# A padded weight stream, grain 74 in two halves, packed last pieces and a result cut at column 352

## The chip, the cores and the metric

The kernel runs on the 8 cores of one Trainium2 chip. All cores run the same program on their own data and send nothing to each other. The time of a run is the device time of the slowest core, in microseconds (us). The number to beat is the median of three runs, 255.11 us (254.84 to 255.76). The profiled execution is one more run of the same kernel.

## What is computed

One decoder block in float32, for 512 tokens of width 1024:

```python
x = x + 0.5 * swiglu(rmsnorm(x, ffn1_norm), w_gate, w_up, w_down)   # D_FF = 2816
p = rmsnorm(x, mix_norm) @ w_in                                     # -> u (512) | v (512) | z (512)
y_a = gelu(u) * (causal_W_s @ rmsnorm_per_head(gelu(v)) + b_s)      # 8 heads, chunks of 128 tokens
y_b = (causal pooling of z over 2, 4, 8, 16 tokens - z) @ w_pool * pool_scale
x = x + concat(y_a, y_b) @ w_out
x = x + 0.5 * swiglu(rmsnorm(x, ffn2_norm), w_gate, w_up, w_down)   # a second set of weights
out = rmsnorm(x, final_norm)
```

Nearly all the bytes are weights: two feed-forward layers of 3 x 1024 x 2816 numbers each, and the two projections of the mixer.

## The kernel before

**Work split.** Each core owns 64 tokens and also computes the 64 tokens before them through the first layer, since the mixer looks back. So each core reads every weight once. There is no sharing between the cores: each has its own copy of the weights in its own input tensor `in_stream`.

**The stream.** The host lays all the weights out in the order of use, as 76 grains (`plan_stream`, `STREAM`). A grain is 128 partitions by 2048 float32, so 8 KB for each partition and 1 MB in all. In memory the rows of a grain lie back to back: row p+1 starts 8192 bytes after row p, and the next grain follows without a gap. Grains 0 to 32 are the first feed-forward layer, 33 to 42 the mixer, 43 to 64 the gate and up weights of the second layer, and 65 to 75 its down weights. `LAST` is 75.

**Who loads.** SyncE (SP) issues all the grains, one DMA each, in order (`load`, L230). They go into a ring of 19 slots, `w_raw`. Before it issues grain n, SP waits until grain n-19 has been used (`w_used`, L232) and until grain n-3 has landed whole (`loaded(n - AHEAD)`, L234). So three grains are on their way at a time. Three small tensors are loaded between grains 19 and 20 (L243 to L245). Two of them, `in_pool` and `in_spatial`, have rows of 2 KB that lie back to back.

**The last grain.** Grain 75 is in `PIECED`. It is loaded as four pieces by four DMAs (L239). Piece i is columns 512i to 512i+511 of every row: 2 KB of each partition, with 8 KB from one partition's part to the next in memory. Each piece has its own semaphore.

**Who uses.** TensorE (PE) takes the grains in order. In the last layer's down product (`down_own`, L338) a grain is two blocks b of 128 rows, and each block has two halves q of the output. For each of the four (b, q) pairs of a grain, `arrived(n, 4 * i)` is called and then `pair` runs two matmuls (L312) with 256 columns. Each float32 matmul is two records in the trace, so one grain is 16 records. `arrived` waits for the whole grain ahead of the first pair, or, for grain 75, for piece i//4 ahead of each pair.

**The end.** When the sum for output half q is complete (`out_done`), ScalarE (ACT) squares and sums it out of PSUM (L474). VectorE (DVE) multiplies both halves by the final gain into `x_gained` (L693). TensorE adds the sums over the partitions (L460), DVE forms the mean (L550), GpSimd (POOL) raises it to the power -1/2 (L703), and `x_gained` is scaled by the result: columns 0 to 255 by DVE (L697, the record stands at L538) and columns 256 to 511 by ACT (L521). SP stores the first part (L249) and ACT's queue the second (L524). The program ends when both stores have landed (L251).

Of the kernel before, what the change touches and what calls it, by code (L numbers as in the profile page):

```python
# [7 lines left out]
ACT = mybir.ActivationFunctionType  # L8
# [3 lines left out]
P = 128  # L12
# [14 lines left out]
BANK = 512  # L27
GRAIN = 2048
BLOCKS = GRAIN // P
RING = 19  # L30
PIECES = 4
CHUNKS = FB // 2
HALO = 16
ZT = OWN + HALO
MIXER_LOADS = 20

GU_BANK, DOWN_BANK = (0, 1), (2, 3)
SUM_BANK, SPREAD_BANK = 4, 5
# [21 lines left out]
N_GRAINS = len(STREAM)  # L60
LAST = N_GRAINS - 1

PACED, AHEAD = 3, 3
AT = {what: n for n, what in enumerate(STREAM)}
PIECED = {LAST}


def build_block(nc: bass.Bass, x_t, stream, columns, pool_w, spatial_w, row_pair, out):
    with ExitStack() as ctx:  # L69
        def sb(name, shape, dt=F32):  # L70
            return ctx.enter_context(nc.sbuf_tensor(name, shape, dt))

        def sem(name):
            return ctx.enter_context(nc.semaphore(name))

        w_raw = sb("w_raw", [P, RING, GRAIN])
# [6 lines left out]
        x_gained = sb("x_gained", [P, BANK])  # L83
# [23 lines left out]
        r = sb("r", [P, 4])  # L107
# [16 lines left out]
        flat = hidden[:, :, :].rearrange("p b t -> p (b t)")  # L124
# [19 lines left out]
        spatial_loaded = sem("spatial_loaded")  # L144
        rows_loaded = sem("rows_loaded")
        w_loaded = [sem(f"w_loaded{s}") for s in range(RING)]
        piece_loaded = {(n, i): sem(f"piece_loaded{n}_{i}") for n in PIECED for i in range(PIECES)}
        half_set = sem("half_set")
        ones_set = sem("ones_set")
        ident_set = sem("ident_set")  # L150
# [43 lines left out]
        gained_ready = sem("gained_ready")  # L194
        out_ready = [sem(f"out_ready{h}") for h in range(2)]
        out_stored = [sem(f"out_stored{h}") for h in range(2)]

        def used(*what):
            return w_used, AT[what] + 1
# [5 lines left out]
        def wide_used(c):  # L205

            return used("gate_up", 1, min(4 * c + 3, FB - 1))

        def quarter(q):
            return slice(q * 2 * P, (q + 1) * 2 * P)  # L210

        def loaded(n):

            return w_loaded[n % RING], 16 * sum(m % RING == n % RING and m not in PIECED for m in range(n + 1))

# [3 lines left out]
        def span(n, lo, width):  # L219
            return w_raw[:, n % RING, lo:lo + width]  # L220

        def piece(i):
            return slice(i * BANK, (i + 1) * BANK)

        half = KD // 2
        block = ctx.enter_context(nc.Block())

        @block.sync
        def _(sp):
            def load(n, pieces=range(PIECES)):  # L230
                if n >= RING:
                    sp.wait_ge(w_used, n - RING + 1)  # L232
                if n >= PACED:
                    sp.wait_ge(*loaded(n - AHEAD))  # L234
                if n not in PIECED:
                    sp.dma_start(w_raw[:, n % RING, :], stream[n]).then_inc(w_loaded[n % RING], 16)
                    return
                for i in pieces:
                    sp.dma_start(w_raw[:, n % RING, piece(i)], stream[n, :, piece(i)]).then_inc(piece_loaded[n, i], 16)  # L239

            for n in range(MIXER_LOADS):
                load(n)
            sp.dma_start(w_pool[:, :], pool_w).then_inc(pool_loaded, 16)  # L243
            sp.dma_start(w_spatial[:, :], spatial_w).then_inc(spatial_loaded, 16)
            sp.dma_start(pair_row[:, :], row_pair).then_inc(rows_loaded, 16)  # L245
            for n in range(MIXER_LOADS, N_GRAINS):
                load(n)
            sp.wait_ge(out_ready[0], 1)
            sp.dma_start(out[:, quarter(0)], x_gained[:, quarter(0)]).then_inc(out_stored[0], 16)  # L249
            for h in range(2):  # L250
                sp.wait_ge(out_stored[h], 16)  # L251

        @block.tensor
        def _(pe):
            HALVES = (slice(0, OWN), slice(OWN, P))

            def arrived(n, i):

                if n in PIECED:
                    if i % 4 == 0:  # L260
                        pe.wait_ge(piece_loaded[n, i // 4], 16)
                elif i == 0:
                    pe.wait_ge(*loaded(n))

# [108 lines left out]
            for k in range(KD):  # L373
                n, i = AT["v", k // 4], k % 4
# [14 lines left out]
            for c in range(PAIRS):  # L389
                for k in range(KD):  # L390
                    i = KD * c + k
                    n = AT["z", i // BLOCKS]
# [5 lines left out]
            for k in range(KD):  # L398
                n, i = AT["u", k // 4], k % 4
# [26 lines left out]
            for at_g, g in enumerate((2, 3, 0, 1)):  # L426
                pe.wait_ge(*((yb_ready, 1) if g >= 2 else (ya_ready, 1)))
                n = AT["out", g]
# [5 lines left out]
                if at_g == 1:  # L434

                    for k in range(KD):
                        c = k % half
# [26 lines left out]
        @block.scalar  # L464
        def _(act):
            def warm_up(at, function):
                nc.scalar.activation(warm[:, at:at + 1], minus_half[:, 0:1], function)

            def squares(cut, n):

                nc.scalar.activation(square[:, cut, :], x_win[:, cut, :], ACT.Square).then_inc(squared, n)  # L471

            def square_own(x, dst, at):
                nc.scalar.activation(square[:, dst, :].rearrange("p k t -> p (k t)"), x, ACT.Square,  # L474
                                     accum_out=sums[:, at:at + 1]).then_inc(squared, 1)

            for h in range(2):
                act.dma_start(x_win[:, h * half:(h + 1) * half, :], x_t[:, h * half:(h + 1) * half, :]).then_inc(
                    x_loaded[h], 16)
                if h == 0:  # L480
                    act.dma_start(cols[:, :], columns).then_inc(cols_loaded, 16)
            act.wait_ge(half_set, 1)
            warm_up(0, ACT.Silu)
            for h in range(2):
                act.wait_ge(x_loaded[h], 16)
                squares(slice(h * half, (h + 1) * half), half)
            for g in range(CHUNKS):
                act.wait_ge(gate_ready, g + 1)
                if g >= 2:
                    act.wait_ge(hidden_ready, g - 1)  # L490
                nc.scalar.activation(silu[:, g % 2, :], gate[:, g % 2, :], ACT.Silu).then_inc(silu_ready, 1)  # L491
            for j in range(KD):
                act.wait_ge(xnew_ready, j + 1)
                squares(slice(j, j + 1), 1)
            warm_up(1, ACT.Gelu_apprx_tanh)
            act.wait_ge(*used("v", 1))
            act.wait_ge(r_ready, 2)
            nc.scalar.activation(v_gelu, ps[:, V_BANK, :], ACT.Gelu_apprx_tanh,
                                 scale=r[:, 1:2]).then_inc(vgelu_ready, 1)
            act.wait_ge(vgelu_ready, 1)  # L500
            nc.scalar.activation(v_square, v_gelu, ACT.Square).then_inc(vsquare_ready, 1)
            act.wait_ge(*used("u", 1))
            act.wait_ge(rdup_ready, 1)
            nc.scalar.activation(u_gelu, ps[:, U_BANK, 0:2 * P], ACT.Gelu_apprx_tanh,
                                 scale=r_dup[:, 0:1]).then_inc(ugelu_ready, 1)
            warm_up(2, ACT.Silu)
            act.wait_ge(x2_ready, 1)
            square_own(x_own[:, :], slice(0, half), 0)
            act.wait_ge(r_ready, 3)
            for c, (_, width) in enumerate(WIDE):  # L510
                act.wait_ge(*wide_used(c))
                if c >= 2:
                    act.wait_ge(hown_ready, c - 1)
                nc.scalar.activation(gated[OWN:, c % 2, 0:width], ps[0:OWN, GU_BANK[c % 2], 0:width], ACT.Silu,  # L514
                                     scale=r[0:OWN, 2:3]).then_inc(silu_ready, 1)
            for q in range(2):
                act.wait_ge(out_done[q], 1)
                square_own(ps[:, OUT_BANK[q], 0:2 * P], slice(2 * q, 2 * q + 2), 1 + q)
            act.wait_ge(gained_ready, 2)
            act.wait_ge(r_ready, 4)  # L520
            nc.scalar.activation(x_gained[:, quarter(1)], x_gained[:, quarter(1)], ACT.Copy,  # L521
                                 scale=r[:, 3:4]).then_inc(out_ready[1], 1)
            act.wait_ge(out_ready[1], 1)
            act.dma_start(out[:, quarter(1)], x_gained[:, quarter(1)]).then_inc(out_stored[1], 16)  # L524

        @block.vector
        def _(dve):
# [9 lines left out]
            def scale(dst, a, column):  # L537
                return nc.vector.tensor_scalar(dst, a, column, None, ALU.mult)  # L538
# [155 lines left out]
                    gained_ready, 1)  # L694
            mean(3)
            dve.wait_ge(r_ready, 4)
            scale(x_gained[:, quarter(0)], x_gained[:, quarter(0)], r[:, 3:4]).then_inc(out_ready[0], 1)  # L697

        @block.gpsimd
        def _(pool):  # L700
# [105 lines left out]
```

## Time and profile before

| | us |
|---|---|
| median of 3 runs | 255.11 (254.84 to 255.76) |
| the profiled execution | 254.98 |
| its span, slowest core (core 2) | 253.3 |
| its spans, all cores | 250.3 to 253.3 |
| PE busy | 222.8 (88% of the span) |
| DVE, ACT, POOL busy | 36.5, 20.6, 5.8 |
| moved by DMA | 81.27 MB, mean 321 GB/s |

Times in the rows are counted from the span's start on the core shown, which is core 2 unless the row says otherwise. "DMA share" is the mean busy share of the core's 16 DMA engines, and GB/s what they moved. "Idle before" is the time that the engine stood still just before an instruction, and the arrow names what ended it. PEclk is the granted clock of TensorE as a share of full speed. The 1.7 us between the span and the execution's time lie outside the first and last instruction.

### The profile page before, as it was taken

How to read it: one execution, taken by the hardware profiler on the slowest of the kernel's cores; microseconds unless marked ns; L12 is line 12 of the kernel's file. 1: busy time of each engine (PE TensorE's matmuls, PEld its weight loads, DVE VectorE, ACT ScalarE, POOL GpSimd, SP SyncE). 2: the span in 40 equal slices, each digit the busy share in tenths (PEclk: the TensorE clock that was granted, in tenths of full speed). 3: DMA queues.
4: the chain of work that ended last, by engine and by line, in shares of the span. 5: the costliest groups of instructions: out<-in, count | busy, mean ns of one | idle time of the engine just before them, and what ended most of it. 6: DMA issues, size and time to landing. Idle time of an engine off the chain costs nothing.

```text
span 253.3 us, 3787 instructions; the slowest of 8 cores (250.3 to 253.3 us)
## 1 busy us (share of the span) xinstructions
PE 222.8 (88%) x1688; PEld 176.0 (69%) x1688; DVE 36.5 (14%) x98; ACT 20.6 (8%) x43; POOL 5.8 (2%) x15
## 2 busy tenths in 40 slices
PE   0069999999999999999999999997999999876663
PEld 0059999999999999799999859652333334444442
DVE  0020111100111111211112102602011111100002
ACT  2000000000000000000000220301010111000002
POOL 1001000000010000000000002000000000000000
PEclk9999999999999999989999999999999999999999
DMA  6999999999999999999999999999999999999971
GB/s 141 291 343 336 335 356 336 342 342 331 333 345 336 339 320 314 343 342 338 339 344 335 345 347 339 333 348 333 295 301 340 345 298 344 351 351 336 349 258 41
DMA packets 12404, 81.27 MB, mean 321 GB/s; under 512 B 1506, under 2 KB 1762, under 8 KB 2788
## 3 DMA queue, kind: packets, MB, share of 16 engines
q1 hardware_dynamic: 11812, 80.36, 95.0%
q10 hardware_dynamic: 576, 0.67, 1.1%
q8 instruction: 13, 0.21, 0.3%
q14 instruction: 3, 0.02, 0.0%
HBM read 80.77 MB, written 0.26 MB: 320 GB/s over the span
## 4 chain that ended last, share of the span: by engine, by line
PE 65%; issue 26%; DMA 6%; DVE 1%; ACTq 0%; POOLq 0%; POOL 0%; ACT 0%
PE ps L289 32%; PE ps L302 16%; PE ps L312 7%; DMA x_win<-in_x 6%; PE ps L394 3%; PE ps L377 3%; PE ps L267 1%; PE ps L368 1%; PE ps L438 0%; PE ps L407 0%; DVE x_own L673 0%; DVE xm L529 0%; PE ps L442 0%; PE ps L415 0%; POOLq L69 0%
## 5 line engine op out<-in xcount | busy, mean ns | idle before, releaser
L289 PE MATMUL ps<-xm,w_raw 128*128 128x128 f32 x704 | 82.4, 281 | 15.0 <-DVE xm L538 15.0
L289 PEld LDWEIGHTS ps<-xm,w_raw 128*128 128x128 f32 x704 | 81.7, 197 | 15.3 <-issue 13.6
L312 PE MATMUL ps<-w_raw,xm 128*64 128x512 f32 (+1 forms) x224 | 43.0, 535 | 1.3 <-DVE xm L529 0.8
L302 PE MATMUL ps<-hidden,w_raw 128*128 128x128 f32 x352 | 42.7, 283 | 0.0
L302 PEld LDWEIGHTS ps<-hidden,w_raw 128*128 128x128 f32 x352 | 41.6, 198 | 0.8 <-issue 0.8
L312 PEld LDWEIGHTS ps<-w_raw,xm 128*64 128x64 f32 x224 | 15.4, 137 | 24.2 <-issue 20.0
L312 PE MATMUL ps<-w_raw,hidden 128*64 128x256 f32 x176 | 21.2, 383 | 8.2 <-DMA w_raw<-in_stream 7.8
L312 PEld LDWEIGHTS ps<-w_raw,hidden 128*64 128x64 f32 x176 | 13.6, 136 | 15.2 <-issue 11.9
L529 DVE TENSOR_TENSOR gated<-ps,r_wide 128x256 f32<-128x256 f32 x11 | 4.7, 425 | 57.9 <-PE ps L289 57.7
L491 ACT ACTIVATE gated<-gated 128x256 f32<-128x256 f32 x11 | 4.6, 416 | 77.9 <-DVE gated L529 77.9
L535 DVE SCALAR_TENSOR_TENSOR h_own<-ps,half_r,gated 64x512 f32<-64x512 f32 (+1 forms) x6 | 4.3, 710 | 27.9 <-ACT gated L514 27.9
L471 ACT ACTIVATE square<-x_win 128x128 f32<-128x128 f32 (+1 forms) x10 | 3.7, 374 | 54.5 <-DVE x_win L532 42.0
L312 PE MATMUL ps<-w_raw,y_t 128*64 128x512 f32 x32 | 7.7, 597 | 0.0
L580 DVE SCALAR_TENSOR_TENSOR scratch<-ps,r_wide 128x128 f32<-128x128 f32 x8 | 2.3, 292 | 35.1 <-PE ps L302 35.1
L394 PE MATMUL ps<-xm,w_raw 128*128 128x80 f32 x64 | 7.4, 276 | 0.0
L377 PE MATMUL ps<-w_raw,xm 128*128 128x512 f32 x16 | 7.3, 602 | 0.0
L394 PEld LDWEIGHTS ps<-xm,w_raw 128*128 128x128 f32 x64 | 7.2, 192 | 0.0
L514 ACT ACTIVATE gated<-ps,r 64x512 f32<-64x512 f32 (+1 forms) x6 | 3.9, 646 | 38.7 <-PE ps L312 29.7
L703 POOL TENSOR_TENSOR r<-means,minus_half 128x1 f32<-128x1 f32 x4 | 2.2, 554 | 190.9 <-DVE means L550 190.9
L538 DVE TENSOR_SCALAR xm<-x_win,cols 128x128 f32<-128x128 f32 x16 | 4.0, 284 | 16.2 <-DMA cols<-in_columns 13.2
L598 DVE COPY hidden<-ps 128x256 f32<-128x256 f32 (+1 forms) x6 | 2.4, 403 | 23.1 <-PE ps L334 22.9
L529 DVE TENSOR_TENSOR hidden<-ps,gated 128x256 f32<-128x256 f32 x11 | 4.7, 425 | 5.3 <-ACT gated L491 5.3
(71 smaller groups left out, 62.2 us busy)
## 6 DMA issues: line engine op xcount, KB each, us to landing
w_raw<-in_stream SPq DMA_DIRECT2D x75, 1024.0 KB, 9.5
w_raw<-in_stream SPq DMA_DIRECT2D x4, 256.0 KB, 7.1
x_win<-in_x ACTq DMA_DIRECT2D x2, 256.0 KB, 12.1
w_pool<-in_pool SPq DMA_DIRECT2D x1, 256.0 KB, 9.6
w_spatial<-in_spatial SPq DMA_DIRECT2D x1, 256.0 KB, 10.5
out_own<-x_gained SPq DMA_DIRECT2D x1, 128.0 KB, 1.8
out_own<-x_gained ACTq DMA_DIRECT2D x1, 128.0 KB, 2.0
cols<-in_columns ACTq DMA_DIRECT2D x1, 16.0 KB, 12.0
```

The lines of the kernel that those rows point to most:

```text
L267: last = nc.tensor.matmul(ps[:, SUM_BANK, 0:1], square[:, k, :], ones[:, 0:1], start=k == 0, stop=k == KD - 1)
L289: last = nc.tensor.matmul(ps[:, GU_BANK[g % 2], cut], block_of(n, KD * side + k), xm[:, k, :], start=k == 0, stop=k == KD - 1)
L302: last = nc.tensor.matmul(ps[:, DOWN_BANK[j % 2], 0:P], block_of(n, i % BLOCKS), hidden[:, b, :], start=b == 0, stop=b == FB - 1)
L312: made = nc.tensor.matmul(ps[rows, bank, 0:width], stat, span(n, lo + e * apart, width), start=first, stop=last)
L377: last = nc.tensor.matmul(ps[:, V_BANK, :], xm[:, k, :], span(n, i * BANK, BANK), start=k == 0, stop=k == KD - 1)
L394: last = nc.tensor.matmul(ps[:, Z_BANK, c * ZT:(c + 1) * ZT], block_of(n, i % BLOCKS), xm[:, k, P - ZT:], start=k == 0, stop=k == KD - 1)
L471: nc.scalar.activation(square[:, cut, :], x_win[:, cut, :], ACT.Square).then_inc(squared, n)
L491: nc.scalar.activation(silu[:, g % 2, :], gate[:, g % 2, :], ACT.Silu).then_inc(silu_ready, 1)
L514: nc.scalar.activation(gated[OWN:, c % 2, 0:width], ps[0:OWN, GU_BANK[c % 2], 0:width], ACT.Silu, scale=r[0:OWN, 2:3]).then_inc(silu_ready, 1)
L529: return nc.vector.tensor_tensor(dst, a, b, ALU.mult)
L535: return nc.vector.scalar_tensor_tensor(out=dst, in0=a, scalar=scalar, in1=b, op0=op0, op1=op1)
L538: return nc.vector.tensor_scalar(dst, a, column, None, ALU.mult)
```

## The change

The stream tensor gets rows of `PITCH` = 2048 + 128 numbers, so 8704 bytes from one row to the next. A load takes the first 2048 numbers of each row, so the transfer has the same 128 rows of 8192 bytes, and 512 bytes behind each are not read. A grain now takes 1,114,112 bytes of memory instead of 1,048,576.

Grain 74 is loaded as two pieces of 1024 columns and grain 75 as four pieces of 512. In both, the host writes each piece as one contiguous stretch of memory: piece i is 128 rows of 4 KB or 2 KB back to back. PE waits for half 0 ahead of the first pair of grain 74 and for half 1 ahead of the third.

At the end DVE scales columns 0 to 351 and ACT columns 352 to 511, and the two stores are cut at the same column. DVE now also waits for `gained_ready` 2, which its own two multiplies raise.

```diff
-PIECES = 4
+PITCH = GRAIN + P
+SHARE = 352
-PIECED = {LAST}
+PIECED = {LAST - 1: 2, LAST: 4}
...
-        piece_loaded = {(n, i): sem(f"piece_loaded{n}_{i}") for n in PIECED for i in range(PIECES)}
+        piece_loaded = {(n, i): sem(f"piece_loaded{n}_{i}") for n, pieces in PIECED.items() for i in range(pieces)}
...
-        def piece(i):
-            return slice(i * BANK, (i + 1) * BANK)
+        def packed(n):
+            flat = stream[n].rearrange("p c -> (p c)")[0:P * GRAIN]
+            return flat.rearrange("(i p c) -> i p c", i=PIECED[n], p=P)
...
                 if n not in PIECED:
-                    sp.dma_start(w_raw[:, n % RING, :], stream[n]).then_inc(w_loaded[n % RING], 16)
+                    sp.dma_start(w_raw[:, n % RING, :], stream[n, :, 0:GRAIN]).then_inc(w_loaded[n % RING], 16)
                     return
-                for i in pieces:
-                    sp.dma_start(w_raw[:, n % RING, piece(i)], stream[n, :, piece(i)]).then_inc(piece_loaded[n, i], 16)
+                width = GRAIN // PIECED[n]
+                for i in range(PIECED[n]):
+                    sp.dma_start(w_raw[:, n % RING, i * width:(i + 1) * width], packed(n)[i]).then_inc(
+                        piece_loaded[n, i], 16)
...
             sp.wait_ge(out_ready[0], 1)
-            sp.dma_start(out[:, quarter(0)], x_gained[:, quarter(0)]).then_inc(out_stored[0], 16)
+            sp.dma_start(out[:, 0:SHARE], x_gained[:, 0:SHARE]).then_inc(out_stored[0], 16)
...
                 if n in PIECED:
-                    if i % 4 == 0:
-                        pe.wait_ge(piece_loaded[n, i // 4], 16)
+                    per = BLOCKS // PIECED[n]
+                    if i % per == 0:
+                        pe.wait_ge(piece_loaded[n, i // per], 16)
...
-            nc.scalar.activation(x_gained[:, quarter(1)], x_gained[:, quarter(1)], ACT.Copy,
+            nc.scalar.activation(x_gained[:, SHARE:], x_gained[:, SHARE:], ACT.Copy,
                                  scale=r[:, 3:4]).then_inc(out_ready[1], 1)
             act.wait_ge(out_ready[1], 1)
-            act.dma_start(out[:, quarter(1)], x_gained[:, quarter(1)]).then_inc(out_stored[1], 16)
+            act.dma_start(out[:, SHARE:], x_gained[:, SHARE:]).then_inc(out_stored[1], 16)
...
             dve.wait_ge(r_ready, 4)
-            scale(x_gained[:, quarter(0)], x_gained[:, quarter(0)], r[:, 3:4]).then_inc(out_ready[0], 1)
+            dve.wait_ge(gained_ready, 2)
+            scale(x_gained[:, 0:SHARE], x_gained[:, 0:SHARE], r[:, 3:4]).then_inc(out_ready[0], 1)
...
-    stream = np.empty((N_GRAINS, P, GRAIN), np.float32)
+    padded = np.zeros((N_GRAINS, P, PITCH), np.float32)
+    stream = padded[:, :, 0:GRAIN]
...
+        if n in PIECED:
+            padded[n].reshape(-1)[0:P * GRAIN] = stream[n].reshape(P, PIECED[n], -1).transpose(1, 0, 2).reshape(-1)
```

## Rows read from the trace of the kernel before

**Rows 1.** The page: busy share of the DMA engines and GB/s, 40 slices.
```profile
DMA  6999999999999999999999999999999999999971
GB/s 141 291 343 336 335 356 336 342 342 331 333 345 336 339 320 314 343 342 338 339 344 335 345 347 339 333 348 333 295 301 340 345 298 344 351 351 336 349 258 41
```

**Rows 2.** Waits of SP's own queue: who waited for what, us in total, times, longest.
```profile
SPq L234 <- DMA w_raw<-in_stream: 155.4, 57, 4.4
...
SPq L236 <- PE ps L312: 0.9, 3, 0.4
...
SPq L236 <- PE ps L302: 0.3, 1, 0.3
```

**Rows 3.** Waits of PE, the same columns.
```profile
PE ps L289 <- DVE xm L538: 15.0, 2, 13.7
PE ps L312 <- DMA w_raw<-in_stream: 8.3, 7, 1.9
PE ps L347 <- DMA w_raw<-in_stream: 1.0, 1, 1.0
```

**Rows 4.** Stretches (SP alone): their length, PEclk, DMA share, GB/s.
```profile
20.00:240.00 220.00, 0.99 1.00 336
```

**Rows 5.** The DMA issues: count, KB each, median us from issue to landing.
```profile
w_raw<-in_stream SPq DMA_DIRECT2D x75, 1024.0 KB, 9.5
w_raw<-in_stream SPq DMA_DIRECT2D x4, 256.0 KB, 7.1
out_own<-x_gained SPq DMA_DIRECT2D x1, 128.0 KB, 1.8
out_own<-x_gained ACTq DMA_DIRECT2D x1, 128.0 KB, 2.0
```

**Rows 6.** Timeline of the end: start us, us, engine line, count, idle before.
```profile
238.23 1.96 SPq L239 DMA_DIRECT2D w_raw<-in_stream  x4
...
240.84 1.95 PE L312 MATMUL ps<-w_raw,hidden 128*64 128x256 f32 x16 [0.33 <-DVE hidden L598]
...
244.68 3.67 PE L312 MATMUL ps<-w_raw,hidden 128*64 128x256 f32 x32 [1.90 <-DMA w_raw<-in_stream]
...
249.58 0.55 POOL L703 TENSOR_TENSOR r<-means,minus_half 128x1 f32<-128x1 f32 x1 [66.56 <-DVE means L550]
250.16 0.35 DVE L538 TENSOR_SCALAR x_gained<-x_gained,r 128x256 f32<-128x256 f32 x1 [0.67 <-POOL r L703]
250.22 0.51 ACT L521 ACTIVATE x_gained<-x_gained,r 128x256 f32<-128x256 f32 x1 [1.36 <-POOL r L703]
250.54 0.35 SPq L249 DMA_DIRECT2D out_own<-x_gained  x1
250.76 0.36 ACTq L524 DMA_DIRECT2D out_own<-x_gained  x1
```

**Rows 7.** Stretches of 1 us about the last loads, columns as in 4.
```profile
240.00:241.00 1.00, 1.00 1.10 410
241.00:242.00 1.00, 1.00 1.00 320
242.00:243.00 1.00, 1.00 0.97 213
243.00:244.00 1.00, 1.00 0.90 295
244.00:245.00 1.00, 1.00 1.04 399
```

**Rows 8.** Instructions by line and shape: busy us, mean ns of one.
```profile
L538 DVE TENSOR_SCALAR xm<-x_win,cols 128x128 f32<-128x128 f32 x16 | 4.0, 284 | 16.2 <-DMA cols<-in_columns 13.2 <-DMA x_win<-in_x 2.6
L538 DVE TENSOR_SCALAR x_gained<-x_gained,r 128x256 f32<-128x256 f32 x1 | 0.4, 353 | 0.7 <-POOL r L703 0.7
L471 ACT ACTIVATE square<-x_win 128x128 f32<-128x128 f32 x8 | 2.5, 311 | 42.0 <-DVE x_win L532 42.0
L471 ACT ACTIVATE square<-x_win 128x512 f32<-128x512 f32 x2 | 1.3, 630 | 12.5 <-DMA x_win<-in_x 12.5
L521 ACT ACTIVATE x_gained<-x_gained,r 128x256 f32<-128x256 f32 x1 | 0.5, 508 | 1.4 <-POOL r L703 1.4
```

**Rows 9.** Stretches of 2 us while `in_pool` and `in_spatial` come in, columns as in 4.
```profile
64.00:66.00 2.00, 1.00 1.03 352
66.00:68.00 2.00, 1.00 0.96 320
68.00:70.00 2.00, 1.00 1.02 330
70.00:72.00 2.00, 1.00 0.99 354
72.00:74.00 2.00, 1.00 1.02 348
```

**Rows 10.** Stretches of 10 us, all engines: the slowest and the fastest, PEclk, DMA share, GB/s last.
```profile
90.00:100.00 10.00, 10.00 (x92) 10.00 (x91) 1.28 (x4) 0.83 (x2) 0.00 (x0) 1.00 1.01 322
...
180.00:190.00 10.00, 10.00 (x50) 3.46 (x48) 1.09 (x4) 1.36 (x2) 0.55 (x1) 1.00 1.01 305
...
220.00:230.00 10.00, 7.64 (x69) 4.91 (x67) 0.00 (x0) 0.00 (x0) 0.00 (x0) 1.00 1.01 352
```

**Rows 11.** Another core (core 0) over the last 1 us stretches, columns as in 4.
```profile
241.00:242.00 1.00, 1.00 0.93 217
242.00:243.00 1.00, 1.00 0.98 205
243.00:244.00 1.00, 1.00 0.90 320
```

More of the change, by code:

```diff
@@ L229, in _, with load @@
         def _(sp):
-            def load(n, pieces=range(PIECES)):
+            def load(n):
                 if n >= RING:
@@ L794 @@
         cores.append({
-            "in_x": x_t, "in_stream": stream, "in_columns": columns,
+            "in_x": x_t, "in_stream": padded, "in_columns": columns,
             "in_pool": np.ascontiguousarray(pool_w), "in_spatial": spatial.reshape(P, A_HEADS * OWN),
```

## Prediction

> **What bounds the kernel now.** I read the page's slices first. From the second slice on the 16 DMA engines are busy nine tenths or more, to within a few us of the end [rows 1]. Then the stretch 20 to 240 us: the DMA share is 1.00 and the rate 336 GB/s [rows 4]. The engines never rest, so the time is set by how fast 76 grains come out of memory. Two views check that. SP's queue waits 155.4 us for grains that have not landed, against 0.9 + 0.3 = 1.2 us put down to PE: the ring of 19 slots hardly ever holds a load back, so a faster stream would run on [rows 2]. PE on its side lags in the first layer and the mixer, catches up in the second layer, and there waits for grains: 8.3 + 1.0 = 9.3 us [rows 3]. That number is also the ceiling. PE begins at 17 us and has its own work to do, so a faster stream can take away these 9.3 us and no more. The other 15.0 us of waiting are the start, for the first inputs, which no grain decides.
>
> The end is read from the timeline. PE finishes grain 73 at 242.79, then stands idle for 1.90 us until grain 74 has landed, and runs grains 74 and 75 in one go, 244.68 to 248.35 [rows 6]. After it the tail: square sums, mean, power, scaling, two stores. It takes from 248.35 to the end of the span at 253.3, some 4.9 us, with no weight load left.
>
> The sum is made against the profiled execution, 254.98 us, whose span is 253.3 on core 2. It lies 0.13 us under the median of the runs.
>
> **Part 1: grain 74 in halves.** The work of a grain in this layer is 3.67 / 2 = 1.84 us, so 0.92 us for a half and 0.46 us for a piece of grain 75 [rows 6]. Before, nothing of grain 74 starts until all of it is there, at 244.6. A grain of 1 MB takes 1.05 MB / 336 GB/s = 3.12 us [rows 4], so the first half should land some 1.5 us ahead of the second, near 243.1. PE is free then (from 242.79) and does it inside its old 1.90 us of idleness. The second half lands at 244.6, is done by 245.5, and now the pieces of grain 75 decide. The four are issued over 1.96 us from 238.23 and land 7.1 us (median) after issue: the last, issued at about 239.8, lands near 246.9 to 247.0 [rows 5, 6]. Its 0.46 us of work ends the PE at about 247.5 instead of 248.35. That is 0.8 us gained on core 2, and the next thing that is late is the last piece, not grain 74. Where grain 75 is late anyway the gain shrinks: the bound from below is 0 (the last piece lands at 247.8 or later), from above 0.92 us, the half that is moved. Added work: one more DMA on SP's queue, some 0.5 us (1.96 / 4) of issue. SP waits for landings most of the time, three grains are in flight, and so it hides; without that cover it would delay grain 75 by 0.5 us. I take 0.8, since core 2 is the slowest and it is core 2's row that I read.
>
> **Part 2: contiguous pieces.** While the 2 KB parts at 8 KB steps come in, the engines stay busy but move little: 213 GB/s at a share of 0.97 on core 2 [rows 7], 217 and 205 GB/s on core 0 [rows 11]. When the 2 KB rows of `in_pool` and `in_spatial`, which lie back to back, are under way, the rate is (352 + 320 + 330 + 354 + 348) / 5 = 341 GB/s [rows 9]. So it isn't the 2 KB that is slow but where the parts lie, all at the same place of an 8 KB step. On core 2 the shortfall from 242 to 244 is (341 - 213) + (341 - 295) = 174 GB/s times 1 us, 0.17 MB, which at 341 GB/s is 0.5 us. Part of it is regained at once, as 399 GB/s in the next stretch shows. The bounds are 0 and 0.7 us; I take 0.4 us, near the shortfall and less what is regained. It brings forward the landing of both grain 74 and the last piece, and so comes on top of part 1.
>
> **Part 3: the cut at column 352.** DVE: 128 columns take 284 ns, 256 take 353 [rows 8], so 0.54 ns a column, and 96 more cost 0.05 us: it ends at 250.56. ACT: from 128 to 512 columns 311 to 630 ns, 0.83 ns a column [rows 8], so 96 fewer take 0.08 us off its 0.51. ACT's store is then issued at 250.68 instead of 250.76. The store of ACT is the one that lands last: 250.76 + 2.0 against 250.54 + 1.8 [rows 5, 6]. It carries 80 KB instead of 128, and SP's 176 KB. The two share the engines, so of the shorter transfer only a part counts, say 0.07 us. Together 0.15 us. Bounds: 0 (SP's longer store becomes the last, at 250.59 + 1.8 + 0.15 = 252.5, still before 252.7) and 0.3. The added wait of DVE for its own two multiplies costs nothing: they are over before POOL's power, which takes 0.55 us, is done [rows 6], and nothing is queued behind that last instruction.
>
> **Part 4: the padded rows.** The number of transfers, rows and bytes stays: 74 grains as 128 rows of 8192 bytes. What moves is where the rows begin. Before, every row of every grain starts at the same place of an 8 KB step; after it they start at 16 different places, 512 bytes apart. The trace has no such load, so its price is bounded. From above: the fastest 10 us show 352 GB/s against 336 [rows 4, 10]. Over the 230 us in which grains land that would be 230 x (1 - 336/352) = 10.5 us, and PE's 9.3 us cut it. From below: 322 GB/s is a slow stretch in which PE and its clock were undisturbed [rows 10], 230 x (336/322 - 1) = 10 us lost; 305 GB/s stands there once too. The nearest rows are those of part 2. They show that the start within the 8 KB matters (213 against 341), but for reads that cover only a quarter of the step; a full row covers all of it, whatever its start, so most of that penalty can't be there. What can be there is the difference between 336 and the 341 GB/s of the stretch in which packed small rows are mixed in. I take two thirds of this, 1.0%, or 2.3 us.
>
> The Trainium skill (DMA: Bandwidth & Descriptors, section "Latency and other measured facts") has a row on the row pitch in HBM: large powers of two slow a copy, from 214 to 207 GB/s at 512 KiB and more above that, a pad of 4 KiB restores the rate and one of 192 B does not. Here the pitch is 8 KB, and this trace shows no loss that could be pinned to it; 512 bytes is much nearer to the pad that failed. By that rule the term would be 0, and the time that of the first rival.
>
> **Sum.** 254.98 - 0.8 - 0.4 - 0.15 - 2.3 = 251.3 us.
>
> **Rivals.**
> 1. The padding does nothing. All full rows cover the whole 8 KB step, so their start is immaterial, and 336 GB/s is simply what two cores at one memory get. For it: the rate keeps to 336 over 220 us. Against it: the rows of part 2, and stretches of 352. Time: 254.98 - 1.35 = 253.6 us. This is also what remains if the skill's rule on small pads holds.
> 2. The padding costs. Reads that were back to back across rows now skip 512 bytes, and each row straddles two 8 KB steps; whatever the memory keeps open for a step is used less well. The place is the whole stream. It decides from the point where the loss exceeds the 1.35 us of parts 1 to 3, so from a rate under 336 x (1 - 1.35/230) = 334 GB/s. At a loss of 1.2%, 332 GB/s, it is 254.98 - 1.35 + 2.8 = 256.4 us; at the 322 of the slow stretch 263. For it: rates in the trace vary from 305 to 352 with nothing else changed. Against: the engines take each row as a transfer of its own already.
> 3. The padding gives much more, and PE becomes the bound. At 345 GB/s the stream ends 230 x (1 - 336/345) = 6.0 us earlier: 254.98 - 6.0 - 1.35 = 247.6. With all 9.3 us of waits gone, parts 1 and 2 no longer count, and it is 254.98 - 9.3 - 0.15 = 245.5. For it: 352 GB/s held for 10 us [rows 10]. Against: it never held for longer.
>
> **Chances.** Forecast (251.3, itself 249.3 to 252.9): 0.44. Rival 1 (253.6): 0.28. Rival 2 (256.4 and above): 0.14. Rival 3 (around 247.6): 0.14. About 0.5%, 1.3 us, is what a measurement here can tell from no change: the band is 253.8 to 256.4. Of rival 1 a third lies under it, 0.10, and 0.18 in it; of rival 2, 0.02 lies in it. So faster 0.44 + 0.14 + 0.10 = 0.68, same 0.20, slower 0.12. The range from 247.6 to 255.6 leaves out half of rival 3 and most of rival 2, some 0.2.
>
> **What will show it.** The rate over 20 to 240 us: about 339 to 340 GB/s by the forecast, 336 by rival 1, 334 or less by rival 2, 345 by rival 3. PE's wait for `w_raw` in the down product falls from 8.3 us to about 5. At the end PE shows grain 74 in two groups with a short gap, and after it short waits for the pieces, with the last matmul 0.5 us behind the last landing. The stretches with the last pieces should show no 213 GB/s. ACT's scaling takes about 0.43 us and DVE's 0.40, and ACT's store is still the last to land. I am wrong if the rate is outside 337 to 343, or if grain 74's first half lands so late that both halves start together.

## The result and the profile after

The changed kernel takes 253.52 us (median of 8 runs, 253.12 to 254.26) against 255.0 for the kernel before (8 runs). The ratio is 0.9935, with a 95% interval of 0.9908 to 0.9963: 1.5 us, or 0.65%, faster. The forecast was 251.3, so 3.7 us faster. The sign was right and the size was less than half. In some executions the cores of one die run at a lower granted clock and the time is some per cent longer; runs that this lengthens clearly are left out of every comparison here.

The profiled execution of the changed kernel took 253.12 us. Its slowest core is core 7, with a span of 251.4 us. The page's slices, for [rows 1]:

```profile
DMA  6999999999999999999999999999999999999971
GB/s 142 272 366 339 329 343 338 348 339 322 320 350 339 335 339 348 335 338 332 347 342 348 331 339 339 325 347 345 340 339 349 336 334 348 340 345 325 326 271 43
```

The waits of PE, for [rows 3]:

```profile
PE ps L299 <- DVE xm L548: 15.7, 2, 14.1
PE ps L322 <- DMA w_raw<-in_stream: 8.0, 8, 1.4
```

The stretch from 20 to 240 us (length, PEclk, DMA share, GB/s), for [rows 4]:

```profile
20.00:240.00 220.00, 1.00 1.00 338
```

The picture has not changed: DMA engines without a rest, and PE waiting 8.0 us for grains in the second layer, where the forecast had about 5. The rate is 338 GB/s where 336 stood [rows 4], and over the eight cores it is 338 or 339 against 336 to 338. My forecast asked for 339 to 340. The issues, for [rows 5]:

```profile
w_raw<-in_stream SPq DMA_DIRECT2D x74, 1024.0 KB, 9.4
w_raw<-in_stream SPq DMA_DIRECT2D x2, 512.0 KB, 8.4
w_raw<-in_stream SPq DMA_DIRECT2D x4, 256.0 KB, 7.7
...
out_own<-x_gained SPq DMA_DIRECT2D x1, 176.0 KB, 1.9
out_own<-x_gained ACTq DMA_DIRECT2D x1, 80.0 KB, 2.0
```

The timeline of the end, for [rows 6]:

```profile
239.59 2.81 PE L322 MATMUL ps<-w_raw,hidden 128*64 128x256 f32 x24 [0.86 <-DMA w_raw<-in_stream]
...
243.44 3.14 PE L322 MATMUL ps<-w_raw,hidden 128*64 128x256 f32 x24 [1.04 <-DMA w_raw<-in_stream]
...
247.81 0.55 POOL L714 TENSOR_TENSOR r<-means,minus_half 128x1 f32<-128x1 f32 x1 [64.91 <-DVE means L560]
248.40 0.40 DVE L548 TENSOR_SCALAR x_gained<-x_gained,r 128x352 f32<-128x352 f32 x1 [0.66 <-POOL r L714]
248.45 0.43 ACT L531 ACTIVATE x_gained<-x_gained,r 128x160 f32<-128x160 f32 x1 [1.35 <-POOL r L714]
248.82 0.35 SPq L258 DMA_DIRECT2D out_own<-x_gained  x1
248.91 0.37 ACTq L534 DMA_DIRECT2D out_own<-x_gained  x1
```

PE runs grain 73 and the first half of grain 74 as one group of 24, waits 1.04 us, and runs the second half and grain 75 as the other 24. DVE and ACT take 0.40 and 0.43 us for their new shares, as worked out. The stretches of 1 us about the last loads (core 7), for [rows 7]:

```profile
240.00:241.00 1.00, 1.00 0.95 311
241.00:242.00 1.00, 1.00 1.05 358
242.00:243.00 1.00, 1.00 1.01 377
243.00:244.00 1.00, 1.00 0.55 209
```

The hole of 213 GB/s at a full DMA share is gone; the 209 here stands at a share of 0.55, when the loads run out.

From all the landing events and transfer records of the two profiles I worked out means over the eight cores:

| mean of 8 cores, us | before | after |
|---|---|---|
| one 8 KB transfer (ns) | 389.0 | 386.1 |
| grain 73 landed | 239.71 | 238.94 |
| last piece landed | 245.88 | 244.72 |
| end of the span | 251.71 | 250.55 |
| last landing to end | 5.83 | 5.83 |

So in these two executions the whole gain is in the loads, and the stretch behind the last landing has not shrunk. That is an average over unlike cores, though, as shown below.

### The profile page after: what moved, and what is told of

Its sections match the earlier page's. It is cut to its first block, busy times and chain, and to the rows that moved or that the text cites. A ratio compares the mean times of both kernels' runs of the same rounds, so it can differ in the third digit from the quotient of the medians.

```text
span 251.4 us, 3790 instructions; the slowest of 8 cores (249.0 to 251.4 us)
## 1 busy us (share of the span) xinstructions
PE 222.1 (88%) x1688; PEld 174.9 (70%) x1688; DVE 36.6 (15%) x98; ACT 20.5 (8%) x43; POOL 5.8 (2%) x15
## 4 chain that ended last, share of the span: by engine, by line
PE 65%; issue 26%; DMA 6%; DVE 1%; ACTq 0%; POOLq 0%; POOL 0%; ACT 0%
PE ps L299 32%; PE ps L312 16%; PE ps L322 7%; DMA x_win<-in_x 6%; PE ps L404 3%; PE ps L387 3%; PE ps L277 1%; PE ps L378 1%; PE ps L448 0%; PE ps L417 0%; DVE xm L539 0%; DVE x_own L683 0%; PE ps L452 0%; PE ps L425 0%; POOLq L74 0%
## 5 line engine op out<-in xcount | busy, mean ns | idle before, releaser
L312 PE MATMUL ps<-hidden,w_raw 128*128 128x128 f32 x352 | 41.1, 277 | 0.0
L312 PEld LDWEIGHTS ps<-hidden,w_raw 128*128 128x128 f32 x352 | 39.9, 192 | 0.8 <-issue 0.8
```

What stands on the lines that cost most here:

```text
L312: last = nc.tensor.matmul(ps[:, DOWN_BANK[j % 2], 0:P], block_of(n, i % BLOCKS), hidden[:, b, :], start=b == 0, stop=b == FB - 1)
```

## The experiments

**How they are read.** Each kernel's figures rest on 4 to 12 runs, made beside the kernel before on the same chip. The time of a run is that of its slowest core; for the kernel before it has a standard deviation of 0.7 to 0.9 us. All eight cores do the same work, so I also use the mean span of all cores whose granted clock was at least 0.98; I call it the core mean. Its interval is from resampling whole runs. Differences are to the kernel before on the same chip. The kernel before itself has core means of 252.4, 252.5, 251.6, 252.3 and 256.3 us in the five sets, so numbers of different sets are compared only through it. Even so such a comparison is weak: the gain of the changed kernel itself is 1.1 to 1.2 us on one chip and 2.1 on another (e18).

| run | ratio of times (95%) | core mean minus before, us (95%) |
|---|---|---|
| e1 padding alone | 0.9986 (0.9953 to 1.0019) | -0.85 (-1.10 to -0.65) |
| e2 all but the padding | 0.9992 (0.9973 to 1.0012) | -0.30 (-0.54 to -0.09) |
| e3 all, pad of 4096 B | 1.0008 (0.9986 to 1.0029) | +0.14 (-0.24 to 0.52) |
| e4 strided halves alone | 0.9996 (0.9970 to 1.0022) | +0.40 (0.19 to 0.64) |
| e5 the changed kernel | 0.9952 (0.9926 to 0.9978) | -1.19 (-1.43 to -0.95) |
| e6 cut at 352 alone | 1.0006 (0.9974 to 1.0038) | +0.03 (-0.27 to 0.35) |
| e7 packed grain 75 alone | 1.0012 (0.9988 to 1.0035) | -0.08 (-0.30 to 0.12) |
| e8 filling of PE, to grain 75 | 0.9981 (0.9954 to 1.0007) | -0.29 (-0.49 to -0.10) |
| e9 64 KB behind each grain | 0.9965 (0.9937 to 0.9993) | -0.79 (-1.03 to -0.55) |
| e10 pad of 256 B | 0.9971 (0.9943 to 0.9999) | -0.88 (-1.05 to -0.73) |
| e11 pad of 1024 B | 0.9968 (0.9942 to 0.9993) | -0.63 (-0.81 to -0.47) |
| e12 pad of 2048 B | 0.9993 (0.9970 to 1.0017) | +0.06 (-0.16 to 0.29) |
| e13 the changed kernel | 0.9952 (0.9926 to 0.9977) | -1.06 (-1.28 to -0.83) |
| e14 64 KB behind each grain | 0.9968 (0.9941 to 0.9994) | -0.67 (-0.88 to -0.44) |
| e15 rows padded, grains 2 MB apart | 0.9956 (0.9934 to 0.9979) | -0.82 (-0.97 to -0.67) |
| e16 rows tight, grains 2 MB apart | 0.9996 (0.9971 to 1.0022) | -0.26 (-0.49 to 0.00) |
| e17 filling of PE, grains 69 to 73 | 0.9920 (0.9870 to 0.9971) | -1.96 (-2.29 to -1.61) |
| e18 the changed kernel | 0.9887 (0.9849 to 0.9925) | -2.11 (-2.44 to -1.78) |

Sets: e1 to e4 (chip 5), e5 to e8 (chip 8), e9 to e12 (chip 14), e13 to e16 (chip 8 again), e17 and e18 (chip 0).

**e1, the padding alone.** The kernel before, with:

```diff
+PITCH = GRAIN + P
-sp.dma_start(w_raw[:, n % RING, :], stream[n])
+sp.dma_start(w_raw[:, n % RING, :], stream[n, :, 0:GRAIN])
```

> The kernel before with 512 unused bytes behind each 8 KB row and nothing else; grain 75's pieces stay 2 KB parts, now 8704 bytes apart. Theory A (the padding quickens the whole stream a little: the changed kernel's 8 KB transfers took 386.1 ns on the mean of 8 cores against 388.9): those transfers take about 386 ns again, grain 73 lands about 0.8 us earlier than before's 239.7 us (mean of cores), and the time is 254.0 to 254.4 us against 255.0. Theory B (the padding does nothing, the difference was run to run): 388 to 390 ns, grain 73 at 239.5 or later, 254.8 to 255.2 us. Theory C (it costs): 391 ns or more and over 255.5 us.

The core mean fell by 0.85 us, the size that theory A gives, and it is 0.55 us (0.29 to 0.81) under e2's on the same chip. The other signs did not come out as A has them. The 8 KB transfers took 387.7 ns, between the two theories though under the 389.1 to 389.5 of e2 to e4. Grain 73 landed at 239.56 us, which is B's figure; that is one execution of each kernel, on different chips. The run times, a ratio of 0.9986 from five runs, show no change.

The trace of e1 holds one more thing. The pieces of grain 75 are still 2 KB parts here, but at steps of 8704 bytes. On its slowest core, core 0 (PEclk, DMA share, GB/s at the end):

```profile
241.00:242.00 1.00, 1.00 0.95 274
242.00:243.00 1.00, 1.00 0.83 266
```

From 1 to 3 us behind the landing of grain 73 the mean rate of the eight cores is 217 GB/s in the kernel before and 196 in e6, both with parts at steps of 8 KB; it is 280 in e1, and 315 in e7, where the pieces are packed. So moving the parts off the same place of an 8 KB step gives about two thirds of what packing gives.

**e2, everything but the padding**: `PITCH = GRAIN` in the changed kernel.

> The changed kernel with rows of 8192 bytes back to back again, all other parts kept (grain 74 in packed halves, packed pieces, cut at 352). Theory A (the padding gives 0.8 us): 254.2 to 254.5 us, transfers at 389 ns, grain 73 landing at about 239.7 us. Theory B (the padding does nothing): the same as the changed kernel, 253.3 to 253.8 us, with all of the gain of 1.5 us kept by parts 1 to 3.

Transfers at 389.3 ns and a core mean 0.30 us under before's. Of the changed kernel's 1.1 to 1.2 us (e5, e13), the padding is worth 0.8 to 0.9, and the three other parts together 0.3. The first of these is a difference across chips, but e1 gives the same directly. Theory B falls.

**e3, a larger pad**: `PITCH = GRAIN + 1024`.

> The changed kernel with 4096 unused bytes behind each row instead of 512. If the size of the pad is what matters and 512 bytes was too small to give the forecast gain, this is where it shows: rate of 340 GB/s or more over 20 to 240 us, transfers under 384 ns, 251 to 252.5 us. If the row start within an 8 KB step doesn't matter, or 512 bytes already does what can be done: 253.3 to 253.8 us, like the changed kernel. If skipped bytes cost: transfers at 390 ns or more and over 254.5 us.

Nothing is left: 0.14 us over before, 0.44 over the kernel without any pad, at a transfer time of 389.1 ns. A larger pad isn't better, it is of no use.

**e4, halves alone, not packed**: in the kernel before, `PIECED = {LAST - 1: 2, LAST: 4}` with the pieces cut out of rows of 8 KB.

> The kernel before with grain 74 loaded as two halves, 4 KB parts at steps of 8 KB, and grain 75's pieces at steps of 8 KB as before; no padding, nothing packed, cut at 256. Theory A (the halves take PE's work off the end): the stretch from the last landing to the end of the span falls from 5.83 us (mean of 8 cores before) to about 5.6, 254.4 to 254.7 us. Rival (the strided halves come in slower, as the pieces do at 205 to 217 GB/s, and eat it): last landing 0.3 to 0.6 us later than before's 245.9 and 255.0 to 255.4 us.

It is 0.40 us slower. The last piece lands 6.75 us after grain 73, against 6.16 before (means of 8 cores). The stretches of its slowest core show why (PEclk, DMA share, GB/s at the end):

```profile
236.00:238.00 2.00, 0.81 0.96 256
238.00:239.00 1.00, 0.81 0.79 184
239.00:240.00 1.00, 0.81 0.86 283
```

More bytes now come as parts at steps of 8 KB, and the hole of [rows 7, 11] is longer. So halving grain 74 pays only together with packing: e2, which differs from e4 by packing and the cut, is 0.70 us (0.47 to 0.99) faster on the same chip.

**e5, the changed kernel again.**

> The changed kernel itself, on the chip of the next three runs, so that they have it beside them. It should stand at 0.990 to 0.996 of the kernel before, with undisturbed cores' spans (granted clock 0.98 or more) some 1.2 to 1.7 us shorter than those of before on the same chip. If padding gives 0.8 us (as the padding alone showed over such cores: 251.6 against 252.4) and the rest 0.3 to 0.5 us, the sum is 1.1 to 1.3 us.

As expected: 0.9952 and 1.19 us. This profile also holds two cores of another kind, told below.

**e6, the cut at column 352 alone.** In the kernel before, `0:SHARE` and `SHARE:` for the two quarters at the end, and DVE's extra wait.

> The kernel before with the result cut at column 352 for scaling and stores, and nothing else. My step: 0.15 us gained, so 3.55 to 3.45 us from the start of POOL's power to the end of the span. Rival: the end is set by when both stores have landed, and the larger store of SP (176 KB) takes back what ACT's shorter scaling gives: still 3.55 us, no gain at all.

The rival holds: +0.03 us. From the start of POOL's power to the end of the span it is 3.55 us on core 0 of e6, and 3.53 on core 0 of e7, which has the old cut. The timeline of core 0 of e6 (start, us):

```profile
248.39 0.55 POOL L705 TENSOR_TENSOR r<-means,minus_half 128x1 f32<-128x1 f32 x1 [65.86 <-DVE means L551]
...
249.49 0.36 ACTq L525 DMA_DIRECT2D out_own<-x_gained  x1
```

Its stores in the list of issues (KB, us to landing):

```profile
out_own<-x_gained SPq DMA_DIRECT2D x1, 176.0 KB, 1.8
out_own<-x_gained ACTq DMA_DIRECT2D x1, 80.0 KB, 2.0
```

The same two views of core 0 of e7:

```profile
248.10 0.55 POOL L714 TENSOR_TENSOR r<-means,minus_half 128x1 f32<-128x1 f32 x1 [67.24 <-DVE means L560]
...
249.28 0.35 ACTq L534 DMA_DIRECT2D out_own<-x_gained  x1
```

```profile
out_own<-x_gained SPq DMA_DIRECT2D x1, 128.0 KB, 1.8
out_own<-x_gained ACTq DMA_DIRECT2D x1, 128.0 KB, 1.9
```

ACT's store is issued 1.10 us after the power instead of 1.18, and then takes 2.0 us instead of 1.9, though it is smaller. In the transfer records of all the profiles the last packet of the two stores ends 2.7 to 2.8 us after the power's start on every core, with either cut: the bytes of the two stores together end at the same time.

**e7, grain 75 packed alone**: `PIECED = {LAST: 4}`, `PITCH = GRAIN`, `SHARE = 256` in the changed kernel.

> The kernel before with grain 75's four pieces each contiguous in memory, no padding, grain 74 whole, cut at 256. My step: the stretches of 205 to 217 GB/s at the end go, and the last piece lands 0.4 us earlier against grain 73's landing: 6.17 us (mean of 8 cores, before) becomes about 5.8. Rival: the pieces then come at the pace of the DMA engines (0.64 us each) in both kernels, and nothing is gained: 6.1 to 6.2 us.

No gain to be seen, -0.08 (-0.30 to 0.12), as the rival says. In its single profile the last piece even landed 6.60 us after grain 73. The stretches are level, as on its core 1:

```profile
241.00:242.00 1.00, 1.00 0.89 305
242.00:243.00 1.00, 1.00 0.88 315
243.00:244.00 1.00, 1.00 1.03 322
244.00:245.00 1.00, 1.00 0.96 363
```

The hole of 213 GB/s has gone and the time has not. The 399 GB/s of the next us [rows 7] makes up only a third of the shortfall, 58 of 174 GB/s times 1 us, so it is not the whole account. The landings show that the four pieces come 0.65 us apart (median of the cores) in the kernel before and in e7 alike, as the rival said. What sets that pace is not shown.

**e8, PE kept busy.** Three 128-column matmuls into a free bank ahead of the grains that PE waits for. The kernel had them ahead of grain 75 as well, one group more than the text of the expectation says.

```diff
+                        if 8 <= b <= 20 and i == 0:
+                            for _ in range(3):
+                                nc.tensor.matmul(ps[:, TABLE_BANK, 0:P], ident[:, :], ident[:, :], start=True, stop=True)
                         arrived(n, 4 * i)
```

> The changed kernel with three extra 128-column matmuls into an unused bank, ahead of each of the six grains 69 to 74 that TensorE waits for, 0.7 us of filling per grain inside waits of 0.7 to 1.9 us. Theory A (on some cores the granted clock falls to 0.5 in the last grains because TensorE is idle there by turns, which costs these cores about 1 us): no core with a clock of 0.5 in the last 15 us before the final matmuls, tails after the last landing all at 5.5 us, 0.3 to 0.5 us less for the slowest core. Rival (the fall doesn't come from idleness): as many cores as in the changed kernel itself show it, no gain, or 0.2 us lost where the filling isn't hidden.

0.9 us behind e5. The timeline of its slowest core, 3, shows that the filling was not hidden:

```profile
245.10 0.94 PE L357 MATMUL ps<-ident 128*128 128x128 f32 x6
245.96 1.95 PE L322 MATMUL ps<-w_raw,hidden 128*64 128x256 f32 x16
```

A group takes 0.94 us, and this one, ahead of grain 75, is on the path to the end. So the run says nothing on the clock; e17 repeats it without this group.

**e9 to e12, where the rows and the grains begin.** e9 puts the rows back to back and leaves 64 KB behind each grain; e10 to e12 pad the rows by 256, 1024 and 2048 bytes.

```diff
+        def whole(n):
+            return stream[n].rearrange("p c -> (p c)")[0:P * GRAIN].rearrange("(p c) -> p c", p=P)
...
-sp.dma_start(w_raw[:, n % RING, :], stream[n, :, 0:GRAIN])
+sp.dma_start(w_raw[:, n % RING, :], whole(n))
```

> The changed kernel with the rows of each grain back to back again (8192 bytes) and one gap of 64 KB behind each grain, so that every grain begins where it does in the changed kernel. Theory A (what helps is that the rows begin at different places, so that the DMA engines don't read the same places at once): the gain of the padding is gone, undisturbed cores at 252.1 to 252.2 us as without padding, against 251.3 for the changed kernel, transfers 389 ns. Theory B (what helps is the place of whole grains): 251.2 to 251.4 us, transfers 386 to 387 ns.

> The changed kernel with 256 unused bytes behind each row. Theory A (the row start matters, and a small shift is enough to spread it): as good as 512 bytes, 251.1 to 251.5 us on undisturbed cores. Rival (only some sizes fit what the memory does with addresses, as 4096 bytes gave 252.6): 251.8 or more.

> The changed kernel with 1024 unused bytes behind each row. If the gain grows with the spread of the row starts: 250.8 to 251.2 us on undisturbed cores. If it is already falling off towards the 252.6 of 4096 bytes: 251.5 to 252.0.

> The changed kernel with 2048 unused bytes behind each row. By a fall-off with size it is at 252.0 to 252.5 us on undisturbed cores, near the 252.6 of 4096 bytes; if 4096 was bad only as half of the 8 KB step (two places for all row starts), 2048 has four and stands between, 251.6 to 252.0.

e9 keeps 0.79 us, half a us more than the kernel without any gap (e2, on another chip), though the rows of a grain lie as they did and all still begin at multiples of 8 KB in the tensor. That fits neither theory alone. For the pad, from 0 to 4096 bytes: -0.30, -0.88, -1.19 and -1.06 (512 bytes), -0.63, +0.06, +0.14. It helps at 256 to 1024 bytes and is gone at 2048. The three values of one chip carry this: 2048 is 0.69 us (0.46 to 0.94) behind 1024. The mean transfer time does not show it, 387.0 ns in e12 against 386.6 in e10 and e11. A larger pad also lengthens the step between grains, to 1.25 MB at 2048 bytes and 1.5 MB at 4096, so the series does not say whether the rows or the grains spoil it. The forecasts by "the more spread the better" missed, and 2048 was no halfway house either.

**e13 to e16, rows against grains on one chip.** e15 and e16 place the grains at steps of exactly 2 MB, with rows 8704 and 8192 bytes apart inside.

```diff
+STEP = 2 * GRAIN
+ROW = GRAIN + P            # e16: GRAIN
...
+            return stream[n].rearrange("p c -> (p c)")[0:P * ROW].rearrange("(p c) -> p c", p=P)[:, 0:GRAIN]
...
-    padded = np.zeros((N_GRAINS, P, PITCH), np.float32)
+    padded = np.zeros((N_GRAINS, P, STEP), np.float32)
```

> The changed kernel beside the next three on one chip: undisturbed cores' spans 1.0 to 1.3 us shorter than those of before.

> Rows back to back, 64 KB behind each grain, on the same chip as the changed kernel. Theory A (row starts do it): 0.3 us better than before, as without padding, so 0.8 to 0.9 us behind the changed kernel. Theory B (grain starts do it): level with the changed kernel within 0.2 us. Half of each (what the last runs suggest across chips): 0.7 to 0.8 us better than before, 0.4 behind the changed kernel.

> Rows 8704 bytes apart, but the grains begin at steps of exactly 2 MB, so that all grains begin at the same place of a large power of two. Theory A: as good as the changed kernel, 1.0 us or more better than before. Theory B: the padding's gain is gone, 0 to 0.3 us better than before, the same as e16.

> Rows back to back and grains at steps of 2 MB. Both theories expect about what no padding at all gives, 0.2 to 0.4 us better than before; if it is worse than that, a larger power of two between grains costs more by itself, and e15 must be read against this run.

Rows tight at 2 MB: -0.26, the same as without any pad at 1 MB (-0.30). Padding the rows there adds 0.56 us (-0.82). Shifting only the grains gives some 0.4 (-0.67 against -0.26 or -0.30). The changed kernel does both, and has -1.06. So there are two sources, of 0.4 to 0.6 us each, and together they give about 0.8. The intervals of these differences are 0.3 us to each side, so it stays open whether they simply add.

The two are not equally well shown. e15 and e16 have stream tensors of the same size, and so have e13 and e14; within each pair only the rows move, and padding them gives 0.56 and 0.39 us. Moving the grains also makes the tensor larger or smaller, and so may put the streams of the cores elsewhere in memory as a whole. No run keeps the size and moves the grains alone by 64 KB, so that rival stands against the 0.4 us.

**e17 and e18, PE kept busy in grains 69 to 73 only**, and the changed kernel beside it: `8 <= b <= 16` in the diff of e8.

> The changed kernel with three extra matmuls ahead of each of grains 69 to 73 only, 0.94 us a group as e8 showed, none from grain 74 on. Theory A (idle TensorE near the end is what lowers its clock, and this matters): fewer cores than in e18 with half clock there, the slowest core 0.2 to 0.5 us faster than in e18. Rival (it is not worth anything, because cores with a disturbed clock are few and get it from elsewhere): level with e18 within 0.2 us, or up to 0.4 us behind where a group outlasts the wait that should hide it.

> The changed kernel on the chip of e17: undisturbed cores 1.0 to 1.2 us below before's, a ratio of 0.995 to 0.996, with 0 to 10 of 96 cores at a granted clock under 0.98.

e17 is level with e18 (254.36 and 254.22 us, each 0.2 uncertain). In both profiles no core is at half clock in grains 69 to 75, so there was nothing for the filling to cure, and theory A is neither borne out nor refuted. The cores with a mean clock under 0.98, 4 of 32 in e17 and 4 of 40 in e18, are of another kind: their mean over the whole span is 0.94. What surprised was e18 itself: on this chip the kernel before has a core mean of 256.3 us, some 4 us more than on the others, and the change gains 2.11 us there where 1.0 to 1.2 had been expected.

No variant beats the changed kernel. The pad of 256 bytes, with -0.88 on another chip, cannot be told from it.

## Why the prediction was wrong

**What held.** The bound: the loads set the time, before and after, with a DMA share of 1.00. The ring holds nothing back. The sign held too, and DVE's and ACT's new durations.

**Part 4, the padding, is the step that failed most.** The term was 2.3 us. It measured 0.85 us by itself (e1) and 0.8 to 0.9 as the difference of e2 to e5 and e13. I took two thirds of the gap between 336 and the 341 GB/s of [rows 9]. Those five stretches of 2 us scatter from 320 to 354 GB/s; their mean can't carry a difference of 1%, and I should have seen that in the rows. The transfer time fell by 0.7% in the first pair of profiles, and e13's (387.6 ns) is 0.4% under e16's (389.0) on the same chip. The mechanism that I named, rows that begin at different places of an 8 KB step, is only a part of it: 0.4 to 0.6 us with the grains held (e13 to e16). Grains 64 KB further apart give 0.4 us with the rows of a grain tight (e14), and a pad of 2048 or 4096 bytes, which also moves the rows, gives nothing (e3, e12). Why the memory answers so was not found.

The row of the Trainium skill that I had put against the term (DMA: Bandwidth & Descriptors, section "Latency and other measured facts") says that at a row pitch of 4 MiB a pad of 4 KiB restores the rate and one of 192 B doesn't. At this pitch of 8 KB the order is the reverse: 256 and 512 bytes give 0.6 and 0.8 to 0.9 us over no pad, and 4096 bytes lose 0.4. So the zero that I had taken from it was wrong as well, though nearer in size than my 2.3.

**Part 1, the halves: 0.8 us was forecast for core 2.** All the parts but the padding are worth 0.30 together (e2), the cut nothing (e6) and packing grain 75 alone 0.08 (e7), so some 0.2 is left for the packed halves, by subtraction across chips and with intervals as wide as itself. The step that failed is the choice of the core. I read the sum from the slowest core's row, and that core was slow just because its grain 74 came late [rows 6]. From the last landing to the end it took 6.26 us. On the other seven cores it was 5.57 to 5.94, because there the last piece already was almost what PE waited for. When the last landing alone decides, it is 5.47 to 5.51 us, as on all eight cores of e13. So the halves could bring 5.83 - 5.49 = 0.34 us in the mean, not 0.8. On the slowest core of the changed kernel it is 5.50, against 6.26, close to the 0.8 that I forecast for that one core. That the first comparison shows 1.5 us and the core means 1.1 to 1.2 needs no cause: its interval runs from 0.9 to 2.3.

**Part 2, packing: 0.4 us was forecast.** The hole in the rate was real and it went, and my reason for it, the place of the parts in an 8 KB step, holds for the larger part (e1). But no time came back: 0.08 (-0.12 to 0.30) in e7. The step that failed is that a fuller rate brings the last piece forward; the pieces land 0.65 us apart with or without the hole. Packing has another use, which I didn't see: it lets the halves in without the 0.4 us that they cost in strided form (e4).

**Part 3, the cut: 0.15 us was forecast, -0.03 (-0.35 to 0.27) measured.** The engine times were right. The step that failed is that ACT's store lands earlier by being shorter: in every profile the two stores end together, at the same time after the power. My bound of 0 was the value.

The sum was 3.65 us: 2.3 + 0.8 + 0.4 + 0.15. In the same order the runs show 0.8 to 0.9, about 0.2, 0.1 and 0, so 1.1 to 1.2 us, as the two sets on chip 8 show for the whole. Rival 1 named the time (253.6), but for the wrong reason, so that this is luck: there the padding did nothing and parts 1 to 3 gave 1.35 us. It is nearly the other way round.

## What to carry to other kernels

Where the loads are the bound, read a rate from hundreds of us or from all the transfer records, not from a few short stretches: here 2 us stretches swing by some 5% to each side of their mean [rows 9]. A tail step is priced on all the cores, since the slowest core is slow for a reason that the next run will not have. With a memory-bound stream at exact powers of two, it is worth trying small shifts of rows and of whole blocks, several sizes of each; here the effect was under 1%, and a larger pad undid it.

## What the runs showed of the hardware

**The granted clock near the end.** Two cores of the first profile of the changed kernel (2 and 4) have a stretch at half of full speed, 1.2 GHz, in the last grains. Core 2, by stretch (length, PE busy and instructions, PEclk, DMA share, GB/s):

```profile
230.00:238.00 8.00, 4.17 (x35) 1.00 0.99 340
238.50:241.80 3.30, 3.30 (x18) 0.50 0.94 337
242.00:248.00 6.00, 4.15 (x36) 1.00 0.04 16
```

In its timeline, the matmuls of grains 73 to 75:

```profile
238.30 7.09 PE L322 MATMUL ps<-w_raw,hidden 128*64 128x256 f32 x48 [1.95 <-DMA w_raw<-in_stream]
```

PE had been busy for 4.17 of the 8 us before it fell. The same 48 matmuls take 6.10 us on core 1 without such a stretch. Core 2's last landing was early, at 243.19, so it still ended before core 7. This is why the mean stretch behind the last landing stood at 5.83 after the change: six cores at 5.46 to 5.73, and these two at 7.10 and 6.34. Such a stretch is seldom and not a mark of the changed kernel: e5, e13 and e18, the same kernel again, show none in the last grains, while e7 shows one on cores 3 and 5, e15 on cores 0 and 1, and e12 on core 0. The filling of e17 neither showed nor excluded that idleness brings it on.

**A whole stage at a lower clock.** In e5, cores 4 and 5 show this (core 5: PE busy, PEclk, DMA share, GB/s):

```profile
150.00:178.00 28.00, 26.43 (x199) 1.00 1.00 337
180.00:215.00 35.00, 35.00 (x142) 0.81 1.00 342
215.00:240.00 25.00, 25.00 (x174) 0.81 1.00 340
```

The grant falls to 0.81, between the two levels of 1.2 and 2.4 GHz, after a stage in which PE was busy for 26.43 of 28 us. From there PE is busy without a gap and never waits for a grain. The core's span is 253.1 us, where undisturbed ones had 249.5 to 251.8. On such a core PE is the bound, and a faster stream gives little. In e5 to e8 the kernel before had 24 such cores of 264 and the changed kernel 10 of 96, with mean spans of 253.7 and 253.3 us. In e13 to e16, on the chip of the same number, the kernel before had 1 of 272, so the chip alone does not decide it. They cap what a better stream can give to the slowest core.

**Gains differ by set.** The same pair of kernels stands at 0.9952 in two sets, both on chip 8, and at 0.9887 on chip 0, where the kernel before is slower and where even the changed kernel (e18) has a rate of only 332 to 335 GB/s from 20 to 180 us. Why the padding, or any part of the change, is worth more there wasn't tried.
